# Gate products of an expert layer: one float32 matmul against two float32r matmuls

**Profiler page.** The page is one execution under the profiler, slowest core; times in us unless marked ns, Lnnn a source line. Parts: engine busy times, 40 slices in busy tenths (PEclk is TensorE's granted clock), DMA queues, the critical chain, the costliest instruction groups (busy, mean ns, idle before and its releaser), DMA issues.

```text
span 2259.7 us, 34706 instructions
## 1 busy us (share of the span) xinstructions
PE 2172.4 (96%) x12708; PEld 1911.3 (85%) x12708; DVE 1702.6 (75%) x2968; ACT 1114.6 (49%) x2089; POOL 580.5 (26%) x451
## 2 busy tenths in 40 slices
PE   8897899899999989999999999999999999999998
PEld 7785797779899989999888888888888888888887
DVE  6957974665566982888398888878778888888966
ACT  5232445654544544554455554555555554555554
POOL 1003420000276897558311111111101111112100
PEclk9999999899999999999999999999999999999999
DMA  6543237223443444776888997888778988887864
GB/s 233 124 120 109 94 98 239 83 75 124 170 154 132 171 156 168 224 235 219 276 337 349 371 362 296 327 319 336 288 286 351 367 349 332 309 331 307 345 220 161
DMA packets 127301, 539.37 MB, mean 239 GB/s; under 512 B 27872, under 2 KB 62160, under 8 KB 66448
## 3 DMA queue, kind: packets, MB, share of 16 engines
q1 hardware_dynamic: 61888, 358.62, 44.7%
q0 software_dynamic: 20656, 141.68, 15.2%
q10 hardware_dynamic: 44640, 37.56, 5.4%
HBM read 507.02 MB, written 28.38 MB: 237 GB/s over the span
## 4 chain that ended last, share of the span: by engine, by line
PE 55%; issue 19%; POOL 12%; DVE 11%; ACT 1%; DMA 0%; POOLq 0%; ACTq 0%; DVEq 0%; SPq 0%
POOL w_parts L502 12%; PE psum L1952 10%; PE psum L1973 10%; PE psum L1975 10%; PE psum L1974 10%; PE psum L1953 5%; DVE experts L928 5%; DVE w_parts L928 3%; PE psum L1611 1%; DVE experts L1520 1%; PE psum L1613 1%; PE psum L1612 1%; ACT w_parts L531 1%; PE psum L1689 1%; DVE experts L1515 1%
## 5 line engine op out<-in xcount | busy, mean ns | idle before, releaser
L531 ACT ACTIVATE w_parts<-ring 128x512 fp32r<-128x512 f32 x1296 | 805.4, 629 | 822.0 <-PE psum L1975 339.8
L928 DVE TENSOR_TENSOR w_parts<-ring,w_parts 128x512 fp32r<-128x512 f32 x1040 | 700.2, 691 | 381.8 <-ACT w_parts L531 376.3
L1952 PE MATMUL psum<-x_parts,w_parts 128*128 128x512 f32 x1280 | 450.1, 397 | 3.2 <-DVE w_parts L928 1.3
L1587 PE MATMUL psum<-x_parts,w_parts 128*128 128x256 f32 (+1 forms) x1344 | 411.7, 306 | 25.0 <-POOL w_parts L502 13.6
L502 POOL TENSOR_TENSOR w_parts<-ring,w_parts 128x512 fp32r<-128x512 f32 x256 | 361.1, 1423 | 196.8 <-ACT w_parts L531 191.3
L1973 PE MATMUL psum<-w_parts,h_parts 128*128 128x512 f32 x1024 | 399.0, 390 | 4.5 <-DVE h_parts L928 2.7
L1975 PE MATMUL psum<-w_parts,h_parts 128*128 128x512 f32 x1024 | 398.4, 389 | 0.0
L1974 PE MATMUL psum<-w_parts,h_parts 128*128 128x512 f32 x1024 | 398.4, 389 | 0.0
L1588 PE MATMUL psum<-x_parts,w_parts 128*128 128x256 f32 (+1 forms) x1344 | 397.3, 296 | 0.0
L1589 PE MATMUL psum<-x_parts,w_parts 128*128 128x256 f32 (+1 forms) x1344 | 397.2, 296 | 0.0
L1953 PE MATMUL psum<-x_parts,w_parts 128*128 128x256 f32 x1280 | 356.9, 279 | 0.0
(11 more groups left out here) (235 smaller groups left out, 2528.8 us busy)
## 6 DMA issues: line engine op xcount, KB each, us to landing
ring<-in_peer_u SPq DMA_DIRECT2D x128, 1024.0 KB, 4.8
ring<-in_peer_v SPq DMA_DIRECT2D x128, 1024.0 KB, 5.3
ring<-in_w_in SPq DMA_DIRECT2D x32, 1024.0 KB, 5.0
ring<-in_w_out SPq DMA_DIRECT2D x16, 1024.0 KB, 4.8
ring<-in_w_pq SPq DMA_DIRECT2D x16, 1024.0 KB, 4.8
g_tmp<-experts ACTq DMA_DIRECT2D x16, 1024.0 KB, 6.1
experts<-g_tmp ACTq DMA_DIRECT2D x16, 1024.0 KB, 8.0
experts<-in_xT SPq DMA_DIRECT2D x8, 640.0 KB, 9.2
```

The source lines that it names most:

```text
L531: act.activation(w_parts[:, q, 0, :], ring[:, b % SLOTS, 512 * q:512 * (q + 1)], ACT.Copy).then_inc(S["w_hi"], 1)
L928: return dve.tensor_tensor(out, a, b, op)
L1587: pe.matmul(out, w_parts[:, q, 0, c], moving(0), start=start, stop=False)
L1952: pe.matmul(bank(b % 2), w_parts[:, q, 0, 128 * d:128 * d + 128], both_of(dc), start=dc == 0, stop=False)
```

**Old kernel.**

| quantity | value |
|---|---|
| time, median of 3 | 2267.26 us (2263.98 to 2267.66) |
| profiled execution: its time, its span | 2261.47 us, 2259.7 us |
| busy share of the span: TensorE, VectorE, ScalarE, GpSimd | 96%, 75%, 49%, 26% |
| granted TensorE clock, mean | 0.992 |
| float32 gate products: first and last start | 896.7 and 1028.5 us |
| VectorE idle before the prompt gates' sums | 43.54 us |
| VectorE idle before its first weight rest of section 0 | 16.92 us |

**Task.**

```python
def peer_ffn(x, w_peer_q, peer_keys, peer_u, peer_v):
    ...
    fv, fp = lax.top_k(cand, PEER_TOPK)
    eidx = jnp.take_along_axis(cidx, fp, axis=-1)
    g = jax.nn.softmax(fv, axis=-1).astype(x.dtype)
    ...
        u = jnp.take(peer_u, eb, axis=0)
        act = jax.nn.gelu(jnp.einsum('td,thkd->thk', xb, u))
        v = jnp.take(peer_v, eb, axis=0)
        return jnp.einsum('thk,thkd->td', gb * act, v)
```

**Change tried.** Every gate is split into a float32r high half and the rest. VectorE builds two gate-weighted one-hot tiles in place of one, all one-hot tiles are float32r, and TensorE adds two float32r products where it did one float32 product. The picks of the sample tokens come ahead of the gates. The exponentials move from block 22 (and 43) to block 24, the gate batches from blocks 25 to 37 to blocks 27 to 44, the reading back from behind block 39 to behind block 46. The one-hot tiles lie in other buffers, and the memory set aside for GpSimd's DMA descriptors is cut to 4096 bytes.

```diff
-GATE_EXP, GATE_FIRST, GATE_LAST, SAMPLE_EXP, SAMPLE_IDS = 22, 25, 37, 43, 46
+GATE_EXP, GATE_FIRST, GATE_LAST, SAMPLE_IDS = 24, 27, 44, 30
...
+        one_parts = sb("one_parts", [P, 3, 1024], F32R)
...
-        oneB = [ex(20480 + 1024 * i, 1024).rearrange("p (t j) -> p t j", t=8) for i in range(2)]
-        oneA = [ex(22528 + 1024 * i, 1024).rearrange("p (t j) -> p t j", t=8) for i in range(2)]
-        gT, iT, jT = (ex(28104 + TP * i, TP) for i in range(3))
+        spare = x_parts[:, :, :, :].rearrange("p a d t -> p (a d t)").rearrange("p (i r c) -> p i r c", i=2, r=4)
+        oneB = [spare[:, i, :, 4 * TP:4 * T] for i in range(2)]
+        oneA_hi = [one_parts[:, i, :] for i in range(2)]
+        oneA_lo = [one_parts[:, 2, :], h_parts[:, :, :, :].rearrange("p a b t -> p (a b t)")]
+        gT_hi, iT, jT = (ex(28104 + TP * i, TP) for i in range(3))
+        gT_lo = ex(26624, TP)
...
-                    if s == 0 and b in (GATE_EXP, SAMPLE_EXP):
-                        for t in (0, 1) if b == GATE_EXP else (2,):
+                    if s == 0 and b == GATE_EXP:
+                        for t in range(NT):
...
-            picks_of(0)
-            picks_of(1)
-            gates_of(0)
-            gates_of(1)
+            for n in range(NT):
+                picks_of(n)
+            chain(dve.scalar_tensor_tensor(eid_f[0:T_SAMPLE, :], pick_i[0:T_SAMPLE, 2, :], float(PK), pick_j[0:T_SAMPLE, 2, :], ALU.mult, ALU.add))
+            dve.tensor_copy(eid[0:T_SAMPLE, :], eid_f[0:T_SAMPLE, :]).then_inc(S["eid"], 1)
+            for n in range(NT):
+                gates_of(n)
...
-                for k, dst in enumerate((gT, iT, jT)):
-                    chain.add(dve.tensor_copy(dst[:, P * n:P * (n + 1)], psum[:, 4 + n, 128 * k:128 * (k + 1)]))
-            chain.wait()
+                here = slice(P * n, P * (n + 1))
+                for k, dst in enumerate((gT_hi.bitcast(F32R), iT, jT)):
+                    chain.add(dve.tensor_copy(dst[:, here], psum[:, 4 + n, 128 * k:128 * (k + 1)]))
+                chain.wait()
+                chain(tt(gT_lo[:, here], psum[:, 4 + n, 0:128], gT_hi[:, here], ALU.subtract))
...
                 tt(eqA, all_keys, ii, ALU.is_equal).then_inc(S["eqa"], 1)
-                tt(oneB[e % 2], all_keys, jj, ALU.is_equal).then_inc(S["one"], 1)
+                tt(oneB[e % 2].rearrange("p r (t j) -> p r t j", t=2), keys_by_two,
+                   spread(jT[:, eight].rearrange("p (r t) -> p r t", r=4).unsqueeze(3), P, 4, 2, PK), ALU.is_equal).then_inc(S["one"], 1)
                 dve.wait_ge(S["eqa"], e + 1)
-                tt(oneA[e % 2], eqA, gg, ALU.mult).then_inc(S["one"], 1)
-
-            picks_of(2)
...
-            gates_of(2)
+                tt(oneA_hi[e % 2].rearrange("p (t j) -> p t j", t=8), eqA, high, ALU.mult).then_inc(S["one"], 1)
+                tt(oneA_lo[e % 2].rearrange("p (t j) -> p t j", t=8), eqA, rest, ALU.mult).then_inc(S["one"], 1)
...
-                pe.wait_ge(S["one"], 2 * (m // 2 + 1))
+                pe.wait_ge(S["one"], 3 * (m // 2 + 1))
...
-                    ins = pe.matmul(psum[:, 2 + m % 3, PK * t:PK * (t + 1)], oneB[m // 2 % 2][:, k, :], oneA[m // 2 % 2][:, k, :],
-                                    start=True, stop=True)
+                    out = psum[:, 2 + m % 3, PK * t:PK * (t + 1)]
+                    to, of = oneB[m // 2 % 2][:, k // 2, PK * (k % 2):PK * (k % 2) + PK], slice(PK * k, PK * (k + 1))
+                    pe.matmul(out, to, oneA_hi[m // 2 % 2][:, of], start=True, stop=False)
+                    ins = pe.matmul(out, to, oneA_lo[m // 2 % 2][:, of], start=False, stop=True)
...
-    nc = bacc.Bacc("TRN2", target_bir_lowering=False, num_devices=1)
+    nc = bacc.Bacc("TRN2", target_bir_lowering=False, num_devices=1, dynamic_dma_scratch_size=4096)
```

More of the change, by code:

```diff
@@ L1462, in _ @@
             all_keys = spread(psum[:, 7, 0:PK].unsqueeze(1), P, 8, PK)
+            keys_by_two = spread(psum[:, 7, 0:PK].unsqueeze(1).unsqueeze(1), P, 4, 2, PK)
             eqA = psum[:, 5:7, :].rearrange("p b (t j) -> p (b t) j", t=4)
@@ L1465, in _ @@
                 eight = slice(8 * e, 8 * e + 8)
-                jj, ii, gg = (spread(w[:, eight].unsqueeze(2), P, 8, PK) for w in (jT, iT, gT))
+                ii, high, rest = (spread(w[:, eight].unsqueeze(2), P, 8, PK) for w in (iT, gT_hi, gT_lo))
                 if e >= 2:
@@ L1469, in _ @@
                 if e:
-                    dve.wait_ge(S["one"], 2 * e)
+                    dve.wait_ge(S["one"], 3 * e)
                 tt(eqA, all_keys, ii, ALU.is_equal).then_inc(S["eqa"], 1)
-                tt(oneB[e % 2], all_keys, jj, ALU.is_equal).then_inc(S["one"], 1)
+                tt(oneB[e % 2].rearrange("p r (t j) -> p r t j", t=2), keys_by_two,
+                   spread(jT[:, eight].rearrange("p (r t) -> p r t", r=4).unsqueeze(3), P, 4, 2, PK), ALU.is_equal).then_inc(S["one"], 1)
                 dve.wait_ge(S["eqa"], e + 1)
-                tt(oneA[e % 2], eqA, gg, ALU.mult).then_inc(S["one"], 1)
-            picks_of(2)
-            chain(dve.scalar_tensor_tensor(eid_f[0:T_SAMPLE, :], pick_i[0:T_SAMPLE, 2, :], float(PK), pick_j[0:T_SAMPLE, 2, :], ALU.mult, ALU.add))
-            dve.tensor_copy(eid[0:T_SAMPLE, :], eid_f[0:T_SAMPLE, :]).then_inc(S["eid"], 1)
-            gates_of(2)
+                tt(oneA_hi[e % 2].rearrange("p (t j) -> p t j", t=8), eqA, high, ALU.mult).then_inc(S["one"], 1)
+                tt(oneA_lo[e % 2].rearrange("p (t j) -> p t j", t=8), eqA, rest, ALU.mult).then_inc(S["one"], 1)
             def low(b, q):
```

**Effect.** Change in run time: +0.37%.

The changed kernel takes 2274.93 us (median, 2268.97 to 2281.27) against 2266.68 us before (2262.92 to 2270.5) in the same comparison: a ratio of 1.0037, 95% interval 1.0029 to 1.0044, so 8.3 us slower. The profiled execution has a span of 2273.7 us, 14.0 us more than that of the kernel before; the latter was profiled in an execution of 2261.47 us, 5.2 us under its median of 2266.68 us, so the two traces lie further apart than the medians.

The account below looks back on a forecast made before the run. TensorE was taken to set the pace in the first hidden section, with VectorE nearly level in the gate blocks. The terms 2.5 + 3 + 2 - 1 + 4 made about 10 us more: 2277 us, range 2262 to 2333.

Parts of the forecast that it names:

- Products on TensorE: First hidden section: weight load sets the pace, 0.22 to 0.24 us again for each of 256 products; 0 to +5 us.
- as dear as a whole float32 product: Rival for the gate products: each float32r matmul costs a whole float32 product, 56 us added, 2330 us; one chance in four.
- its time halve with its columns: Rival for the gate products: float32r spacing falls to 0.06 us, TensorE saves 26 us, VectorE bounds gate blocks; 2261 us.
- VectorE's fourth operation: Gate blocks: VectorE's loop grows from 114.5 to 152 us, nearly level with TensorE's 160 us; about 3 us of waits.
- VectorE's first one-hot tiles come later: Start of the gate blocks: first round about 2 us later, with the subtraction and the added operation.
- The reading back one block before its use: After block 46: landing takes 8.0 us, a block 5.7 us, two small steps follow; about 4 us of new wait.
- Sample picks into idle time: Sample picks move into VectorE's idle time but slow GpSimd's parts as much there; about 0.
- One pair of table loads less: One pair of table loads goes; -1 us.

Follow-up runs that it names:

- the float32r form: Changed kernel with gates read back behind block 45 and gate batches in blocks 28 to 44: 2262.72 us, ratio 0.9981 to the kernel before.
- the float32 form: Kernel before's float32 products, three VectorE operations; picks first, batches in blocks 28 to 44, reading back behind block 45: 2262.85 us, ratio 0.9984.

**Why the prediction was right.**

The forecast was about 10 us slower (2277 us); measured were 8.3 us (2274.93 against 2266.68 us). The direction was right, and so was the reason for more than half of the sum, the two ends of the gate blocks. That the total came so close is partly luck: 5.5 us were forecast for the new products and for waits on VectorE, which cost under 1 us together; the reading back (5.7 us by experiment, forecast 4), the sample picks (about 1.4 us, forecast 0) and the table loads (0, forecast -1) made up for most of that.

**The main cause is the new schedule, and most of it the late reading back of the gates, not the arithmetic of the new products.** With only the schedule put into the kernel before, its float32 products kept, the time rose by 6.1 us to 2272.69 us. With nothing but the reading back moved one block earlier the changed kernel took 2269.27 us, 5.7 us less. With the gate products begun one block later as well it took 2262.72 us, 12.2 us less than the changed kernel and 3.9 us less than the kernel before: that second edit also removes a wait of 3.5 us that the kernel before had.

- *Products on TensorE, forecast 0 to +5 us: measured nearly 0.* The argument was that the weight load sets the pace of a short matmul, since float32 products with 32 columns were no faster than those with 128. The cost held: float32r products of 128 columns start 0.11 us apart, each instruction of a float32 product 0.11 us as well, and either form makes two. With both ends mended the float32r form took 2262.72 us and the float32 form 2262.85 us, and in their traces the gate blocks took 161.15 and 160.42 us. That it is the load was argued and not varied: the rows show a floor of 0.11 us that neither 32 moving columns nor the format lowered. The Trainium skill, "TensorE: Matmul & The Clock Gate", section "LDWEIGHTS (loading the stationary operand)", gives P / 1.2 ns for P weight columns. An estimate from it for 128 columns is 107 ns, and the spacing of 0.11 us agrees; one load is 0.19 us long in the trace, as loads overlap.
- *Two rivals fell.* A float32r product of 128 columns is not as dear as a whole float32 product (that would have added 56 us, which makes 2333 us and not the 2330 us given), nor does its time halve with its columns (0.12 us at 256, 0.11 us at 128).
- *VectorE's fourth operation, forecast about 3 us of waits within the gate blocks: none to be seen.* In the changed kernel VectorE needs 155 us (57.0 + 39.5 + 38.9 + 19.5) over a stretch of 160 us and still waits 10.1 us for TensorE. This rests on spreading the products over 18 blocks: the split in the 13 blocks of before cost 22.5 us, with VectorE setting the pace.
- *VectorE's first one-hot tiles come later, forecast 2 us: the wait ahead of the first product grew by 1.9 us (3.5 to 5.4 us).* The size was right. TensorE comes out of that wait at the lower level, with a granted clock of 0.62 over the next 5 us, for which the forecast had no term; but in the kernel before it did so too, 3.6 us long in place of 4.5, so little of the difference is the clock's. The whole stretch, with the wait, the clock and all 256 products, came out 2.7 us longer.
- *The reading back one block before its use, forecast 4 us: the wait grew by 2.0 us, and the half clock behind it cost 1.6 us.* The size was near (undoing it gave 5.7 us), but its parts were others: the first data were used 5.0 us after the issue and not 8.0, the small steps behind them took 3.5 us (1095.66 to 1099.16), and the clock was not named.
- *Sample picks into idle time, forecast 0: about +1.4 us.* They slow GpSimd, and with it TensorE, wherever they stand: 6.3 us in their new place, 4.9 us in the old one (blocks 41 and 42: 7.56 + 8.87 us less 2 x 5.76). TensorE's waits for GpSimd from 740 to 1130 us add up to 14.8 us in place of 13.6. From 862 to 884 us in the changed kernel every GpSimd subtraction that began while VectorE was in one of its element by element operations on 64 x 2048 elements (3.3 us each) took 3.2 to 3.3 us, every other one 1.3 to 1.4 us. VectorE's idle time was free; the time it took from GpSimd was not. This was read from the traces and not tried alone.
- *One pair of table loads less, forecast -1 us: 0.* In the kernel before, the block with the sample picks' exponentials ended 1.41 us late (7.17 us in place of 5.76), and the next made it up (4.35 us).

The smaller memory for GpSimd's DMA descriptors was not tried alone. The form with it and the form without it take the same time with both ends mended (2262.72 and 2262.85 us); unless it offset something in the split, that leaves it little room.

**What to carry to other kernels.**

When a phase is stretched over more blocks, look first at both of its ends: when its first product can be ready, and how long before their use its results are fetched; here one block of lead at each end was worth 12.2 us, and the rewritten arithmetic nothing that stands clear of the noise. Price a wait of TensorE with the clock behind it as well: in the changed kernel it nearly doubled the cost of 2 us more of waiting. Count the instructions of a short matmul before changing its number format: here two float32r products took as long as one float32 product, since either form makes two instructions 0.11 us apart. Idle time of one engine is free to use only if no other engine is slowed by it.

**What was not expected of the hardware.**

The clock fell behind a wait of TensorE of only 2.9 us in the changed kernel: the first outputs then came 0.43 us apart (1099.62, 1100.05, 1100.47 us) and, once the clock was back, 0.23 us apart. It need not fall: with the schedule alone a wait of 2.7 us at the same place left it at 1.00. In the split with 13 blocks, where TensorE waited often but, past the first wait of 5.4 us, some 1.3 us at a time ((10.5 - 5.4) / 4), the granted clock was 0.91 from 940 to 1040 us.
